# Decay rows of the second block's attention: from one-hot matmuls in the scores to a broadcast and a GpSimd add

## The chip, the cores and the metric

The kernel runs on one core of one Trainium2 chip. The metric is device time in microseconds (us) of one execution, as the median of several. The trace that is read below is of one profiled execution of the kernel before.

## What is computed

Two transformer blocks are run one after the other on 256 positions of width 2048, all in float32. The change lies in the second block, in its forgetting attention, with 8 heads of 128 columns and 272 rows (16 meta tokens and the 256 positions). Cut to that part, the reference is:

```
c = cumsum(log_sigmoid(f_logit), axis=1)        # one decay row of 272 numbers for each head
s = einsum('bqhd,bkhd->bhqk', q, k) * scale
bias = c[query] - c[key]
s = where(query >= key, s + bias, -inf)
o = softmax(s) @ v
```

So each score gets the decay of its query added, and that of its key taken away, and keys behind the query are shut out. The kernel works with the negated sum, so that the key's part is added as a row and the query's part as a column.

## The kernel before

**Weights.** All big products are matmuls with the weights as the still operand. A weight piece of 128 partitions x 1024 numbers goes through a ring of four slots: SyncE (SP) fetches it into `raw` (`piece`, line 550; the DMA is issued on line 553, as soon as VectorE is done with what the slot held), ScalarE (ACT) rounds it to `w_hi` (line 1368, after TensorE has used up the slot's earlier piece), VectorE (DVE) takes the rest to `w_lo` (line 1927), and TensorE (PE) makes three matmuls of each 128x128 tile: low weights by high activations, high by low, high by high (lines 851 to 853). A panel is 8 such pieces (4 in some stages) and gives 512 output columns in four PSUM banks `acc`. Each engine has its own program, written out by hand in the order in which it runs; between the pieces of a panel other work is hung in as hooks: `{4: [softmax_in]}` means behind piece 4.

**The stages around the change.** `f2` projects the forget logits, `u2` (two panels) the pooling input, and `g2` (eight panels) the gates. While `u2` runs, the decay rows are made: ACT takes logs (`f_logs`, lines 1663 to 1669), DVE sums them along the positions (`cumulated`, line 2270, which raises `c_ready`), PE turns them into columns (line 1140), and DVE stores them negated in `cq`. Besides, the rows are split in two parts that the fast matmul form holds, `fx_hi` by ACT (line 1683) and `fx_lo` by DVE (line 2282).

**The attention.** Head h of the attention is hung into panel h of `g2`, so that its steps lie between the panel's matmuls:

- GpSimd (POOL), `stage2`, lines 756 to 763: once the scores of head h-1 are there (`s2_ready`), it fills `e8`, an 8x128 tile whose row h is ones, and copies the queries to `q_st2` (line 761); once the values of head h-1 are turned (`vt2_ready`), it copies the values to `v_st2` (line 763).
- PE behind piece 0, `score`, lines 1148 to 1163: for each of the three tiles in `TILES2` (128 queries by 144 keys, 128 by 272, and 2 by 16) two matmuls of `e8` with `fx_lo` and `fx_hi` spread the head's decay row over the tile's rows in PSUM (line 1159), and a float32 matmul adds the scores (line 1161, which the trace shows as two instructions).
- DVE behind piece 4, `softmax_in`, lines 2288 to 2300: scores plus the query's column plus `mask2`, the causal mask (zero or -1e30) that POOL makes once; then the row maxima (`nm2_ready`).
- ACT behind piece 5: the exponentials. DVE behind piece 6, `softmax_out`: division by the sums (line 2307, `p2_ready`) and a copy of the turned values.
- PE behind piece 2 turns the values (`v_rows`), behind piece 4 the probabilities (`probs_t`, which waits for `p2_ready`), and behind piece 6 makes the head's output (`values`, lines 1189 to 1197).

The first block has an attention of the same build with no decay: there `score` is four float32 matmuls of 128 and 256 columns (line 1032) with nothing between them.

Of the kernel before, what the change touches and what calls it, by code (L numbers as in the profile page):

```python
# [28 lines left out]
P = 128  # L29
# [89 lines left out]
def at_least(eng, sem, value):  # L119

    if isinstance(value, int) and value <= 0:
        return
    eng.wait_ge(sem, value)
# [90 lines left out]
def memory(nc, ctx, A):  # L214
# [100 lines left out]
    x = g_at + 32 * LIVE * 4  # L315
    M.o_hi = put("o_hi", [P, 8 * LIVE], F32R, x)
    M.o_lo = put("o_lo", [P, 8 * LIVE], F32R, x + 8 * LIVE * 4)
    M.e8 = put("head_row", [HEADS, P], F32R, offset=x + 6 * LIVE * 4 + 16)
    M.fx = put("log_f", [HEADS, 2 * ROWS], offset=x + 14 * LIVE * 4 + 16)
    x = (x + 14 * LIVE * 4 + 16 + 2 * ROWS * 4 + 31) // 32 * 32  # L320
    M.ssum = put("sumsq", [P, ROWS], offset=x)
# [12 lines left out]
    M.q_st2 = put("q_staged2", [P, LIVE + 2], offset=z + 6048)  # L334
    M.v_st2 = put("v_staged2", [P, ROWS], offset=z + 7104)
    M.v_rows2 = put("v_rows2", [P, 3 * P], offset=z + 8192)
    M.fx_hi = put("log_f_hi", [HEADS, ROWS], F32R, z + 9728)
    M.fx_lo = put("log_f_lo", [HEADS, ROWS], F32R, z + 10816)


    M.F = put("ffn_act", [P, FC * SEQ], offset=q0)
# [22 lines left out]
    def sem(name):  # L364
        return ctx.enter_context(nc.semaphore(name))
# [49 lines left out]
    M.ssum_done = sem("ssum_done")  # L415
    M.f_ln = sem("f_ln")
    M.c_ready = sem("c_ready")
    M.fxh_ready = sem("fxh_ready")
    M.fxl_ready = sem("fxl_ready")
    M.cq_t = sem("cq_t")  # L420
    M.cq_ready = sem("cq_ready")
    M.q2_ready = sem("q2_ready")
# [123 lines left out]
def sp_program(M, sp):  # L546
# [80 lines left out]
        with sp.Fori(0, job[name].n) as i:  # L627
            panel(job[name], i)
    panel(job["f2"], 0)
    for name in ("u2", "g2", "attn_o"):  # L630
        with sp.Fori(0, job[name].n) as i:
            panel(job[name], i)
    panel(job["pool_w"], 0)
# [38 lines left out]
def pool_program(M, pool):  # L672
# [72 lines left out]

    pool.wait_ge(M.act_ready, M.mk["qkv2"] + 16)
    for row, _, c0, n, rows in TILES2:
        part = M.mask2[0:rows, c0:c0 + n]
        ch.step(pool.memset(part, 0.0))
        ch.step(pool.affine_select(out=part, in_=part, compare_op=ALU.is_ge, fill=NEG,  # L750
                                   base=row, pattern=[[-1, n]], channel_multiplier=1),
                wait=False)
    ch.wait()
    pool.memset(M.v_rows2[:, :], 0.0).then_inc(M.masks_done, 1)

    def stage2(h):

        at_least(pool, M.s2_ready, h)
        pool.wait_ge(M.acc_free[3], job["kv2"].free0[3] + 4)
        pool.tensor_copy(M.e8[:, :], M.ident[0:HEADS, ds(h, 1)].broadcast_to((HEADS, P)))  # L760
        pool.tensor_copy(M.q_st2[:, 0:LIVE], M.qkv[:, ds(h * ROWS + LIVE0, LIVE)]).then_inc(M.q2_ready, 1)
        at_least(pool, M.vt2_ready, h)
        pool.tensor_copy(M.v_st2[:, :], M.qkv[:, ds((16 + h) * ROWS, ROWS)]).then_inc(M.v2_ready, 1)

    stage2(0)
    with pool.Fori(0, HEADS - 1) as i:
# [54 lines left out]
def pe_program(M, pe):  # L821
# [324 lines left out]
    def unit2(h, k_off):  # L1146

        def score():
            pe.wait_ge(M.q2_ready, h + 1)
            if isinstance(h, int) and h == 0:  # L1150
                pe.wait_ge(M.cq_ready, 1)
                pe.wait_ge(M.fxl_ready, 1)
            else:
                pe.wait_ge(M.pt2_a, h)
                pe.wait_ge(M.pt2_d, h)
            for row, x, _, n, rows in TILES2:
                wide = n if rows < P else ROWS
                for fx in (M.fx_lo, M.fx_hi):
                    pe.matmul(M.X[0:rows, x:x + wide], M.e8[:, 0:rows], fx[:, 0:wide],
                              start=fx is M.fx_lo and rows == P, stop=False, skip_group_check=True)  # L1160
                ins = pe.matmul(M.X[0:rows, x:x + n], M.q_st2[:, row - LIVE0:row - LIVE0 + rows],
                                M.qkv[:, ds(k_off, n)], start=False, stop=True, skip_group_check=True)
            ins.then_inc(M.s2_ready, 1)

        def v_rows():
            pe.wait_ge(M.v2_ready, h + 1)
            at_least(pe, M.vr2_ready, h)
            for t in range(2):
                transpose(M.Y[:, t * P:(t + 1) * P], M.v_st2[:, t * P:(t + 1) * P])
            transpose(M.Y[0:META, 2 * P:3 * P], M.v_st2[:, 2 * P:ROWS]).then_inc(M.vt2_ready, 1)  # L1170

        def probs_t():
            pe.wait_ge(M.p2_ready, h + 1)
            pr, t1 = M.prob2, FIRST
            transpose(M.X[:, 0:P], pr[:, 0:P])
            transpose(M.X[:, P:2 * P], pr[:, t1:t1 + P])
            transpose(M.X[0:META, 2 * P:3 * P], pr[:, P:FIRST])
            transpose(M.X[0:META, 3 * P:3 * P + 2], pr[0:2, t1 + ROWS:t1 + ROWS + META], 2)
            transpose(M.X[:, 512:512 + P], pr[:, t1 + P:t1 + 2 * P])
            transpose(M.X[0:META, 512 + P:512 + 2 * P], pr[:, t1 + 2 * P:t1 + ROWS]).then_inc(M.pt2_ready, 1)  # L1180

        def values():
            pe.wait_ge(M.pt2_a, h + 1)
            pe.wait_ge(M.pt2_d, h + 1)
            pe.wait_ge(M.vr2_ready, h + 1)
            at_least(pe, M.o2_done, h)
            vr, pt = M.v_rows2, M.probT2
            z = 512
            pe.matmul(M.Y[:, z + 2:z + LIVE], vr[:, 0:P], pt[:, 0:2 * P], start=True, stop=False,
                      skip_group_check=True)  # L1190
            pe.matmul(M.Y[:, z + 2:z + 2 + P], vr[0:META, P:2 * P], pt[0:META, 2 * P:3 * P], start=False, stop=False,
                      skip_group_check=True)
            pe.matmul(M.Y[:, z:z + 2], vr[0:META, 0:P], pt[0:META, 3 * P:3 * P + 2], start=False, stop=False,
                      skip_group_check=True)
            pe.matmul(M.Y[:, z + 2 + P:z + LIVE], vr[:, P:2 * P], pt[:, 3 * P + 2:4 * P + 2], start=False, stop=False,
                      skip_group_check=True)
            pe.matmul(M.Y[:, z + 2 + P:z + LIVE], vr[0:META, 2 * P:3 * P], pt[0:META, 4 * P + 2:5 * P + 2],
                      start=False, stop=True, skip_group_check=True).then_inc(M.o2_ready, 1)

        return {0: [score], 2: [v_rows], 4: [probs_t], 6: [values]}  # L1200
# [140 lines left out]
def act_program(M, act):  # L1341
# [336 lines left out]

    panel(u2, 0, {2: [f_stored, f_logs]})

    def log_f_hi():
        act.wait_ge(M.c_ready, 1)
        act.activation(M.fx_hi[:, :], M.fx[:, ROWS:2 * ROWS], ACT.Copy).then_inc(M.fxh_ready, 1)

    panel(u2, 1, {2: [u_stored(0)], 3: [log_f_hi]})

    def exps2(h):
        def go():
# [29 lines left out]
    ao, pw, ao3, po, o2 = job["attn_o"], job["pool_w"], job["attn_o3"], job["pool_o"], job["out2"]  # L1718

    def o_done(c):  # L1720
        act.wait_ge(M.o2_done, c + 1)

    oh = pairs(4, "attn_o", lambda c: M.qkv[:, c * ROWS:c * ROWS + LIVE],
# [190 lines left out]
def dve_program(M, dve):  # L1914
# [362 lines left out]
        dve.wait_ge(M.cq_ready, 1)  # L2277

    panel(u2, 0, {4: [cumulated]})
    def log_f_lo():  # L2280
        dve.wait_ge(M.fxh_ready, 1)
        dve.tensor_tensor(M.fx_lo[:, :], M.fx[:, ROWS:2 * ROWS], M.fx_hi[:, :].bitcast(FP32), ALU.subtract
                          ).then_inc(M.fxl_ready, 1)

    panel(u2, 1, {5: [log_f_lo], 7: [c_columns]})

    def hooks2(h):
        def softmax_in():
            dve.wait_ge(M.s2_ready, h + 1)
            at_least(dve, M.pt2_ready, h)  # L2290
            if isinstance(h, int):
                dve.wait_ge(M.masks_done, 1)
            for t, (_, x, p, n, rows) in enumerate(TILES2):
                ch.step(stt(M.prob2[0:rows, p:p + n], M.X[0:rows, x:x + n], M.cq[0:rows, ds(8 * t + h, 1)],
                            M.mask2[0:rows, p:p + n], ALU.add, ALU.add), wait=False)
            ch.wait()
            for t, (_, x, p, n, rows) in enumerate(TILES2):
                ins = dve.tensor_reduce(M.nmax[0:rows, t:t + 1], M.prob2[0:rows, p:p + n], AX.X, ALU.max,
                                        negate=True)
            ins.then_inc(M.nm2_ready, 1)  # L2300

        def softmax_out():
            dve.wait_ge(M.e2_ready, h + 1)
            ch.step(dve.reciprocal(M.rinv[:, 0:3], M.sums[:, 0:3]))
            for t, (_, x, p, n, rows) in enumerate(TILES2):
                part = M.prob2[0:rows, p:p + n]
                ins = dve.tensor_scalar(part, part, M.rinv[0:rows, t:t + 1], 0.0, ALU.mult, ALU.add)
            ins.then_inc(M.p2_ready, 1)
            dve.wait_ge(M.vt2_ready, h + 1)
            at_least(dve, M.o2_ready, h)  # L2310
            dve.tensor_copy(M.v_rows2[:, 0:2 * P], M.Y[:, 0:2 * P])
            dve.tensor_copy(M.v_rows2[0:META, 2 * P:3 * P], M.Y[0:META, 2 * P:3 * P]).then_inc(M.vr2_ready, 1)

        def probs_d():
            dve.wait_ge(M.pt2_ready, h + 1)
            at_least(dve, M.o2_ready, h)
            dve.tensor_copy(M.probT2[:, 3 * P + 2:4 * P + 2], M.X[:, 512:512 + P])
            dve.tensor_copy(M.probT2[0:META, 4 * P + 2:5 * P + 2], M.X[0:META, 512 + P:512 + 2 * P]
                            ).then_inc(M.pt2_d, 1)

        return {4: [softmax_in], 6: [softmax_out], 7: [probs_d]}
# [222 lines left out]
```

## Time and profile before

| what | value |
|---|---|
| median of 3 runs | 2012.47 us (2012.29 to 2013.76) |
| profiled execution: its span, first to last instruction | 2009.9 us |
| what a timed run has beyond that span | 2.4 to 3.9 us |
| TensorE busy | 98% of the span |
| TensorE weight loads, VectorE, ScalarE, GpSimd busy | 94%, 64%, 49%, 7% |
| mean granted TensorE clock | 0.998 of full speed |
| DMA | 391.79 MB, mean 195 GB/s |

The trace has the span of the profiled execution and not its time, so that a change of the span is carried to the median as it is. TensorE's busy time is no measure of how well it works, since its instructions overlap; the chain of waits tells what one of them adds. That chain follows the work that ended last back to the start, and it lies on TensorE for 90% of the span.

### The profile page before, as it was taken

To read this page: it belongs to the slowest core of one execution; us is meant where nothing else is said; L and a number is where in the kernel's file an instruction comes from. 1 tells how busy PE (TensorE), PEld (TensorE's weight loads), DVE (VectorE), ACT (ScalarE), POOL (GpSimd) and SP (SyncE) were. 2 spreads that over 40 slices of the span, in tenths; PEclk is the share of its full clock that TensorE was granted. 3 is DMA by queue.
4 is the path that set the end of the run, shared out by engine and by line. 5 is a ranking of instruction groups with operands and counts; after the bars stand their busy time and mean duration, and the time that the engine had idled before them with its cause. 6 is when DMAs were issued, how large, how long until landed. Compare 5 with 4: busy or idle time off the path is not lost.

```text
span 2009.9 us, 39463 instructions
## 1 busy us (share of the span) xinstructions
PE 1976.9 (98%) x15382; PEld 1885.0 (94%) x15382; DVE 1288.2 (64%) x1667; ACT 985.3 (49%) x1430; POOL 139.4 (7%) x148
## 2 busy tenths in 40 slices
PE   6999999999999999999999999999999999999998
PEld 5999999999999999999999999999999999988886
DVE  6776788775677544444457754776776777665455
ACT  4344456555645444444445454645444544444444
POOL 0000000000002000000004211000100000000000
PEclk9999999999999999999999999999999999999999
DMA  9987866565555665555554565366566656665553
GB/s 349 375 299 264 280 220 200 167 213 163 161 168 161 186 174 171 164 156 152 148 154 147 199 200 167 116 202 192 170 189 207 188 169 203 209 203 188 189 195 138
DMA packets 188106, 391.79 MB, mean 195 GB/s; under 512 B 11955, under 2 KB 17632, under 8 KB 185568
## 3 DMA queue, kind: packets, MB, share of 16 engines
q1 hardware_dynamic: 186992, 388.03, 60.1%
q10 hardware_dynamic: 1024, 2.51, 0.4%
q8 instruction: 63, 1.03, 0.2%
q14 instruction: 27, 0.22, 0.0%
HBM read 388.39 MB, written 2.10 MB: 194 GB/s over the span
## 4 chain that ended last, share of the span: by engine, by line
PE 90%; DVE 5%; DMA 2%; ACT 2%; issue 1%; SPq 0%; DVEq 0%; ACTq 0%
PE acc L851 20%; PE acc L853 20%; PE acc L852 19%; PE acc L1304 2%; PE acc L1306 2%; PE acc L1305 2%; PE psum_y L852 2%; PE psum_x L852 2%; PE psum_x L853 2%; PE psum_y L851 2%; PE psum_y L853 2%; PE psum_x L851 2%; DVE w_lo L1927 2%; DMA raw<-in_w_in 1%; ACT w_hi L1368 1%; PE psum_y L1304 1%
## 5 line engine op out<-in xcount | busy, mean ns | idle before, releaser
L1927 DVE TENSOR_TENSOR w_lo<-raw,w_hi 128x1024 fp32r<-128x1024 f32 (+1 forms) x644 | 811.1, 1272 | 608.6 <-ACT w_hi L1368 606.4
L1368 ACT ACTIVATE w_hi<-raw 128x1024 fp32r<-128x1024 f32 (+1 forms) x644 | 671.4, 1049 | 781.6 <-PE acc L853 479.3
L851 PE MATMUL acc<-act_hi,w_lo 128*128 128x258 f32 (+2 forms) x3360 | 947.9, 282 | 5.4 <-DVE store L2060 1.3
L853 PE MATMUL acc<-act_hi,w_hi 128*128 128x258 f32 (+2 forms) x3360 | 936.1, 279 | 0.0
L852 PE MATMUL acc<-act_lo,w_hi 128*128 128x258 f32 (+2 forms) x3360 | 935.9, 279 | 0.0
L851 PEld LDWEIGHTS acc<-act_hi,w_lo 128*128 128x128 f32 x3360 | 630.9, 188 | 14.8 <-issue 11.2
L852 PEld LDWEIGHTS acc<-act_lo,w_hi 128*128 128x128 f32 x3360 | 631.0, 188 | 0.6 <-issue 0.5
L853 PEld LDWEIGHTS acc<-act_hi,w_hi 128*128 128x128 f32 x3360 | 631.0, 188 | 0.0
L851 PE MATMUL psum_x<-act_hi,w_lo 128*128 128x258 f32 x352 | 97.8, 278 | 0.0
L852 PE MATMUL psum_x<-act_lo,w_hi 128*128 128x258 f32 x352 | 97.6, 277 | 0.0
L852 PE MATMUL psum_y<-act_lo,w_hi 128*128 128x258 f32 x352 | 97.6, 277 | 0.0
L851 PE MATMUL psum_y<-act_hi,w_lo 128*128 128x258 f32 x352 | 97.5, 277 | 0.0
L853 PE MATMUL psum_x<-act_hi,w_hi 128*128 128x258 f32 x352 | 97.3, 277 | 0.0
L853 PE MATMUL psum_y<-act_hi,w_hi 128*128 128x258 f32 x352 | 97.3, 276 | 0.0
L812 POOL TENSOR_TENSOR ffn_act<-gelu_gate,conv_val 128x1024 f32 x11 | 35.2, 3203 | 503.1 <-DVE conv_val L1921 503.1
L1304 PE MATMUL acc<-w_hi,down_lo 128*128 128x512 f32 x168 | 66.2, 394 | 0.0
L851 PEld LDWEIGHTS psum_x<-act_hi,w_lo 128*128 128x128 f32 x352 | 65.9, 187 | 0.1
L853 PEld LDWEIGHTS psum_x<-act_hi,w_hi 128*128 128x128 f32 x352 | 66.1, 188 | 0.0
L853 PEld LDWEIGHTS psum_y<-act_hi,w_hi 128*128 128x128 f32 x352 | 66.0, 188 | 0.0
L852 PEld LDWEIGHTS psum_x<-act_lo,w_hi 128*128 128x128 f32 x352 | 66.0, 187 | 0.0
L852 PEld LDWEIGHTS psum_y<-act_lo,w_hi 128*128 128x128 f32 x352 | 66.0, 187 | 0.0
L851 PEld LDWEIGHTS psum_y<-act_hi,w_lo 128*128 128x128 f32 x352 | 65.9, 187 | 0.0
(336 smaller groups left out, 2359.4 us busy)
## 6 DMA issues: line engine op xcount, KB each, us to landing
raw<-in_w_in SPq DMA_DIRECT2D x272, 512.0 KB, 3.7
raw<-in_w_ffn_up SPq DMA_DIRECT2D x176, 512.0 KB, 4.5
raw<-in_w_ffn_down SPq DMA_DIRECT2D x88, 512.0 KB, 3.6
ada_w<-in_w_ada SPq DMA_DIRECT2D x64, 512.0 KB, 10.8
raw<-in_w_out SPq DMA_DIRECT2D x64, 512.0 KB, 4.3
ada_x<-in_w_ada SPq DMA_DIRECT2D x16, 1024.0 KB, 5.9
raw<-in_w_attn_o SPq DMA_DIRECT2D x16, 512.0 KB, 3.8
raw<-in_w_pool_o SPq DMA_DIRECT2D x16, 512.0 KB, 4.4
```

What stands on the lines that cost most here:

```text
L812: pool.tensor_tensor(M.F[:, ds(i * 4 * SEQ, 4 * SEQ)], M.gg[:, :], M.vt[:, :], ALU.mult).then_inc(M.F_ready, 1)
L851: pe.matmul(out, w_lo, a_hi, start=c == 0, stop=False)
L852: pe.matmul(out, w_hi, a_lo, start=False, stop=False)
L853: ins = pe.matmul(out, w_hi, a_hi, start=False, stop=last)
L1304: pe.matmul(out, d_lo, w_hi, start=start, stop=False)
L1305: pe.matmul(out, d_hi, w_lo, start=False, stop=False)
L1306: ins = pe.matmul(out, d_hi, w_hi, start=False, stop=False)
L1368: act.activation(M.hi[s][:, 0:job.width], M.raw[s][:, 0:job.width], ACT.Copy).then_inc(M.hi_ready[s], 1)
L1927: dve.tensor_tensor(M.lo[s][:, 0:job.width], M.raw[s][:, 0:job.width], M.hi[s][:, 0:job.width].bitcast(FP32), ALU.subtract).then_inc(M.lo_ ...
```

## The change

The decay rows no longer go through TensorE. SP writes the eight rows (8 x 272 numbers) to a buffer in HBM and reads them back as one broadcast, 2176 numbers to each of the 128 partitions (`c_all`, 1088 KB). For each head POOL adds the head's part of it to the causal mask, which now lies in `causal2`, and writes the sum to `mask2` with three adds (`decay_mask`). `softmax_in` reads `mask2` as before, but waits for the sum of its own head. The matmuls of line 1159, the one-hot tile `e8` and the split into `fx_hi` and `fx_lo` are gone. The diff, cut to its core:

```diff
-    M.e8 = put("head_row", [HEADS, P], F32R, offset=x + 6 * LIVE * 4 + 16)
+    M.c_all = put("c_broadcast", [P, HEADS * ROWS], offset=x + 5 * LIVE * 4 + 24)
...
+    M.causal2 = put("causal2", [P, FIRST + ROWS + META], offset=z + 9728)
...
+    def decay_rows():
+        sp.wait_ge(M.c_ready, 1)
+        sp.dma_start(M.c_rows_hbm[0, :, :], M.fx[:, ROWS:2 * ROWS]).then_inc(M.c_out, 16)
+
+    def decay_broadcast():
+        sp.wait_ge(M.c_out, 16)
+        sp.dma_start(M.c_all[:, :], M.c_rows_hbm.rearrange("a h r -> a (h r)").broadcast_to((P, HEADS * ROWS))
+                     ).then_inc(M.c_all_in, 16)
+
+    panel(job["u2"], 0)
+    panel(job["u2"], 1, {4: [decay_rows], 6: [decay_broadcast]})
...
+    def decay_mask(h):
+
+        pool.wait_ge(M.c_all_in, 16)
+        for _, _, c0, n, rows in TILES2:
+            ins = pool.tensor_tensor(M.mask2[0:rows, c0:c0 + n], M.causal2[0:rows, c0:c0 + n],
+                                     M.c_all[0:rows, ds(h * ROWS, n)], ALU.add)
+        ins.then_inc(M.masks_done, 1)
+
     def stage2(h):
 
-        at_least(pool, M.s2_ready, h)
+        at_least(pool, M.nm2_ready, h)
         pool.wait_ge(M.acc_free[3], job["kv2"].free0[3] + 4)
-        pool.tensor_copy(M.e8[:, :], M.ident[0:HEADS, ds(h, 1)].broadcast_to((HEADS, P)))
         pool.tensor_copy(M.q_st2[:, 0:LIVE], M.qkv[:, ds(h * ROWS + LIVE0, LIVE)]).then_inc(M.q2_ready, 1)
         at_least(pool, M.vt2_ready, h)
         pool.tensor_copy(M.v_st2[:, :], M.qkv[:, ds((16 + h) * ROWS, ROWS)]).then_inc(M.v2_ready, 1)
+        decay_mask(h)
...
             if isinstance(h, int) and h == 0:
                 pe.wait_ge(M.cq_ready, 1)
-                pe.wait_ge(M.fxl_ready, 1)
...
             for row, x, _, n, rows in TILES2:
-                wide = n if rows < P else ROWS
-                for fx in (M.fx_lo, M.fx_hi):
-                    pe.matmul(M.X[0:rows, x:x + wide], M.e8[:, 0:rows], fx[:, 0:wide],
-                              start=fx is M.fx_lo and rows == P, stop=False, skip_group_check=True)
                 ins = pe.matmul(M.X[0:rows, x:x + n], M.q_st2[:, row - LIVE0:row - LIVE0 + rows],
-                                M.qkv[:, ds(k_off, n)], start=False, stop=True, skip_group_check=True)
+                                M.qkv[:, ds(k_off, n)], start=True, stop=True)
...
     def o_done(c):
+        act.wait_ge(M.masks_done, HEADS)
         act.wait_ge(M.o2_done, c + 1)
...
-            if isinstance(h, int):
-                dve.wait_ge(M.masks_done, 1)
+            dve.wait_ge(M.masks_done, h + 1)
```

On TensorE, this is the program from the end of piece 0 of a `g2` panel to the start of piece 1, in the kernel before; `head_row` is `e8`.

```order
L853 MATMUL acc<-act_hi,w_hi_53 128x258
L1149 REGISTER_ALU
L1159 MATMUL psum_x<-log_f_lo,head_row 128x272 [waits pt2_d,pt2_a,q2_ready]
L1159 MATMUL psum_x<-log_f_hi,head_row 128x272
L1161 ISA
L1161 MATMUL psum_x<-qkv,q_staged_145 128x144
L1161 MATMUL psum_x<-qkv,q_staged_145 128x272
L1159 MATMUL psum_x<-log_f_lo,head_row 2x16
L1159 MATMUL psum_x<-log_f_hi,head_row 2x16
L1161 MATMUL psum_x<-qkv,q_staged_145 2x16
```

The pair of line 1159 in front of the 272-key tile reads like the first pair and is not shown again. The same place of the changed kernel, where line 1176 is the old 1161:

```order
L1176 MATMUL psum_x<-qkv,q_staged_145 128x144
L1176 MATMUL psum_x<-qkv,q_staged_145 128x272
L1176 MATMUL psum_x<-qkv,q_staged_145 2x16
```

Six of the nine matmuls are gone, and the three that stay follow each other.

On GpSimd, this is the loop that prepares the heads, before the change:

```order
L760 ISA [waits acc_free3,s2_ready]
L760 COPY head_row<-ident 8x128
L761 ISA
L761 COPY q_staged_145<-qkv 128x258
L763 ISA [waits vt2_ready]
L763 COPY v_staged_146<-qkv 128x272
```

The same loop in the changed kernel, where `causal_148` is the causal mask and `mask_144` what `softmax_in` reads:

```order
L780 ISA [waits acc_free3,nm2_ready]
L780 COPY q_staged_145<-qkv 128x258
L782 ISA [waits vt2_ready]
L782 COPY v_staged_146<-qkv 128x272
L772 ISA [waits c_all_in]
L772 TENSOR_TENSOR mask_144<-causal_148,c_broadcast 128x144
L772 TENSOR_TENSOR mask_144<-causal_148,c_broadcast 128x272
L772 TENSOR_TENSOR mask_144<-causal_148,c_broadcast 2x16
```

One small copy goes, three adds come behind the copy of the values, and the loop starts on the maxima of the head before instead of its scores.

## Rows read from the trace of the kernel before

**Rows 1.** The page: busy time of each engine, and the chain that ended last by engine.
```profile
PE 1976.9 (98%) x15382; PEld 1885.0 (94%) x15382; DVE 1288.2 (64%) x1667; ACT 985.3 (49%) x1430; POOL 139.4 (7%) x148
...
PE 90%; DVE 5%; DMA 2%; ACT 2%; issue 1%; SPq 0%; DVEq 0%; ACTq 0%
```

**Rows 2.** Who waited for whom, PE, 780 to 1080 us: total, times, longest (us).
```profile
PE acc L851 <- ACT qkv L1640: 0.7, 1, 0.7
```

**Rows 3.** Chain of waits, panel 1 of g2, the score block: start us, us, what.
```profile
871.81 0.44 PE psum_x L1159 x2
872.26 0.44 PE psum_x L1161 x2
872.70 0.44 PE psum_x L1159 x2
873.14 0.66 PE psum_x L1161 x2
873.80 0.12 PE psum_x L1159 x2
873.92 0.13 PE psum_x L1161 x2
874.05 0.31 PE acc L851
```

**Rows 4.** Line 1159: count, ns min/median/max, first and last start, forms.
```profile
L1159 PE MATMUL psum_x<-log_f_lo,head_row x24: 166/387/392, 844.0 to 1040.5; 8*128 8x272 f32 x16, 8*2 8x16 f32 x8
```

**Rows 5.** First block's score: chain of waits at 403 us, and all of line 1032.
```profile
403.69 1.31 PE psum_x L1032 x8
...
L1032 PE MATMUL psum_x<-store,q_staged x64: 270/328/382, 375.0 to 568.9; 128*128 128x128 f32 x32, 128*128 128x256 f32 x32
```

**Rows 6.** Chain of waits, panel 1 of g2, the turning of the values and behind it.
```profile
879.81 0.33 PE psum_y L866 x3
880.14 0.12 PE acc L851
```

**Rows 7.** Timeline of panel 1 of g2, VectorE, then TensorE: start us, us, instruction [idle].
```profile
874.21 0.91 DVE L1921 SCALAR_TENSOR_TENSOR prob<-psum_x,c_q,mask 128x144 f32<-128x144 f32 x3
...
881.00 1.23 DVE L1927 TENSOR_TENSOR w_lo<-raw,w_hi 128x1024 fp32r<-128x1024 f32 x1 [1.56 <-ACT w_hi L1368]
...
882.35 0.70 DVE L2307 TENSOR_SCALAR prob<-prob,rinv 128x144 f32<-128x144 f32 x3
...
885.54 0.96 PE L866 MATMUL psum_x<-ident,prob 128*128 128x128 f32 x6
```

**Rows 8.** GpSimd: timeline of panel 1 of g2, and its adds of line 738.
```profile
880.32 0.41 POOL L763 COPY v_staged<-qkv 128x272 f32 x1 [5.47 <-PE psum_y L866]
...
L738 POOL TENSOR_TENSOR sumsq<-sumsq,squares x24: 742/772/1575, 601.3 to 1229.8; 128x272 f32<-128x272 f32 x12, 128x258 f32<-128x258 f32 x12
```

**Rows 9.** Timeline behind the attention: a VectorE subtraction under a GpSimd add.
```profile
1061.44 3.95 DVE L2330 TENSOR_TENSOR o_lo<-qkv,o_hi 128x258 fp32r<-128x258 f32 x1
...
1061.31 3.80 POOL L779 TENSOR_TENSOR pool_a<-u 128x2168 f32<-128x2168 f32 x1
```

**Rows 10.** Timeline of u2 (DVE, ACT), and DMA issues of the page (median us to landing).
```profile
797.98 0.71 DVE L2270 TENSOR_TENSOR_SCAN log_f<-ones,rstd_tmp 8x272 f32<-8x272 f32 x1
...
808.54 1.23 DVE L1927 TENSOR_TENSOR w_lo<-raw,w_hi 128x1024 fp32r<-128x1024 f32 x1 [1.81 <-ACT w_hi L1368]
...
814.62 1.23 DVE L1927 TENSOR_TENSOR w_lo<-raw,w_hi 128x1024 fp32r<-128x1024 f32 x1 [1.81 <-ACT w_hi L1368]
...
828.72 1.06 ACT L1368 ACTIVATE w_hi<-raw 128x1024 fp32r<-128x1024 f32 x1 [1.98 <-PE acc L853]
...
out<-y_out SPq DMA_DIRECT2D x8, 256.0 KB, 2.2
...
post_gain_rows<-in_ffn_post_g SPq DMA_DIRECT2D x1, 1024.0 KB, 5.9
```

**Rows 11.** A panel of g2: us, busy PE, PEld, DVE, ACT, POOL, PEclk, DMA share, GB/s.
```profile
870.00:897.00 27.00, 27.00 (x218) 25.12 (x217) 13.18 (x22) 11.47 (x20) 1.04 (x3) 1.00 0.51 148
```

More of the change, by code:

```diff
@@ L336, in memory @@
     M.v_rows2 = put("v_rows2", [P, 3 * P], offset=z + 8192)
-    M.fx_hi = put("log_f_hi", [HEADS, ROWS], F32R, z + 9728)
-    M.fx_lo = put("log_f_lo", [HEADS, ROWS], F32R, z + 10816)
+    M.causal2 = put("causal2", [P, FIRST + ROWS + META], offset=z + 9728)
     M.F = put("ffn_act", [P, FC * SEQ], offset=q0)
@@ L417, in memory @@
     M.c_ready = sem("c_ready")
-    M.fxh_ready = sem("fxh_ready")
-    M.fxl_ready = sem("fxl_ready")
+    M.c_all_in = sem("c_all_in")
+    M.c_out = sem("c_out")
+    M.c_rows_hbm = nc.dram_tensor("decay_rows", (1, HEADS, ROWS), FP32).ap()
     M.cq_t = sem("cq_t")
@@ L629, in sp_program @@
     panel(job["f2"], 0)
-    for name in ("u2", "g2", "attn_o"):
+    def decay_rows():
[7 more added lines that the diff above has]
+    panel(job["u2"], 1, {4: [decay_rows], 6: [decay_broadcast]})
+    for name in ("g2", "attn_o"):
         with sp.Fori(0, job[name].n) as i:
@@ L747, in pool_program @@
     for row, _, c0, n, rows in TILES2:
-        part = M.mask2[0:rows, c0:c0 + n]
+        part = M.causal2[0:rows, c0:c0 + n]
         ch.step(pool.memset(part, 0.0))
@@ L753, in pool_program @@
     ch.wait()
-    pool.memset(M.v_rows2[:, :], 0.0).then_inc(M.masks_done, 1)
+    pool.memset(M.v_rows2[:, :], 0.0)
+    def decay_mask(h):
[4 more added lines that the diff above has]
+        ins.then_inc(M.masks_done, 1)
     def stage2(h):
-        at_least(pool, M.s2_ready, h)
+        at_least(pool, M.nm2_ready, h)
         pool.wait_ge(M.acc_free[3], job["kv2"].free0[3] + 4)
-        pool.tensor_copy(M.e8[:, :], M.ident[0:HEADS, ds(h, 1)].broadcast_to((HEADS, P)))
         pool.tensor_copy(M.q_st2[:, 0:LIVE], M.qkv[:, ds(h * ROWS + LIVE0, LIVE)]).then_inc(M.q2_ready, 1)
@@ L1679, in act_program @@
     panel(u2, 0, {2: [f_stored, f_logs]})
[L1681 to L1685, printed above, removed]
+    panel(u2, 1, {2: [u_stored(0)]})
     def exps2(h):
@@ L2279, in dve_program @@
     panel(u2, 0, {4: [cumulated]})
[L2280 to L2285, printed above, removed]
+    panel(u2, 1, {7: [c_columns]})
     def hooks2(h):
```

## The prediction, made before the changed kernel ran

> **What bounds the kernel now.** Four views, in this order. The page says that TensorE is busy for 98% of the span, and that the chain of work that ended last lies on it for 90% [rows 1]. A busy TensorE can still be one that stands in waits, so the second view is its waits between 780 and 1080 us, the stages u2 and g2 in which the whole change lies: one wait of 0.7 us in 300 us [rows 2]. So in these stages TensorE runs from matmul to matmul, and what is taken from its queue is taken from the time, as long as nobody becomes late who is now in time. The third view is the chain of waits through one score block, which tells what each group adds to the path [rows 3]; the fourth is the timelines of the engines that TensorE waits for there [rows 7 to 10]. ScalarE and VectorE are busy for 11.47 and 13.18 of the 27 us of a g2 panel, and the DMA engines for 0.51 of it, at a granted clock of 1.00, that is at the 2.4 GHz level [rows 11]. None of them is near to becoming the bound when a panel gets one or two us shorter.
>
> **What TensorE loses.** The block of a head is seven entries of the chain [rows 3]: 0.44 (pair of one-hot matmuls), 0.44 (144-key scores), 0.44 (pair), 0.66 (272-key scores), 0.12 (small pair), 0.13 (16-key scores) and 0.31 (first matmul of the next piece), together 2.54 us. The one-hot matmuls number 24 of the low part and as many of the high part, in 8 heads [rows 4]. What goes with them:
>
> - The three pairs themselves: 0.44 + 0.44 + 0.12 = 1.00 us for each head.
> - The two big score matmuls get cheaper too. In the first block the same kind of float32 matmul stands with no 8-row matmul between: 8 instructions (64 in 8 units, half of 128 and half of 256 columns, two for each matmul) take 1.31 us [rows 5]. That is two matmuls of 128 and two of 256 columns, 768 columns in all, or 1.71 ns a column. At this price 144 + 272 columns cost 0.71 us, where they now cost 0.44 + 0.66 = 1.10. The 0.39 us between is about 0.2 us at each of the two places where an operand of 8 rows gives way to one of 128 rows. Where both sides have 128 rows, no such step is seen: three turnings of values, the last into 16 columns, take 0.33, 0.11 each, and the matmul behind them 0.12 [rows 6].
> - The 16-key matmul I leave at 0.13 and the entry behind it at 0.31. The entry could fall to 0.12 as behind the turnings [rows 6], but the matmul in front is short and may not hide the next weight load; the nearest row is its own, so I keep that.
>
> New block: 0.71 + 0.13 + 0.31 = 1.15 us; saved: 2.54 - 1.15 = 1.39 us a head, 8 x 1.39 = 11.1 us. Bounds: the pairs alone give 8 x 1.00 = 8.0 us; if the last entry falls to 0.12 and the 16-key matmul hides whole, 1.39 + 0.19 + 0.13 = 1.71, or 13.7 us.
>
> The profiled span of 2009.9 would become 1998.8. The timed runs lie 2.4 to 3.9 us above that span, and the median of 2012.47 becomes 2012.47 - 11.1 = **2001.4 us**.
>
> A rule speaks against a sum this large: the Trainium skill, "TensorE: Matmul & The Clock Gate", Back-to-back issue gap, puts the gap of a matmul at N / 2.4 + 2.5 ns for N columns, with an issue floor of about 25 ns. By that the six matmuls cost 4 x 0.116 + 2 x 0.025 = 0.51 us a head, an estimate, and the sum would be 4.1 us, or 2008.4. The main matmuls of 258 columns agree with it (0.12 us in the chain [rows 6]), the one-hot pairs don't (0.44 for two of 272 columns [rows 3]). The trace's figure stands in the sum, and what would make it shrink to the columns is rival 1.
>
> **What the others get.**
>
> *The broadcast.* c_ready comes with the scan that ends at 798.7 [rows 10]. SP is at piece 4 of the second u2 panel when VectorE has finished that panel's piece 0, at 809.8, so the wait in decay_rows costs nothing. The 8.5 KB go out then; the nearest rows are the stores of 256 KB that land after 2.2 us [rows 10]. The broadcast follows the issue of piece 6 at 815.9, 6 us later, so that its wait is over as well; if it isn't, SP stands with piece 7 and the g2 pieces behind it. The 1088 KB are nearest to the broadcast of the gains, 1024 KB in 5.9 us [rows 10]: landed at about 822. Piece 7 is issued one piece (3.04 us) after 815.9 and shares the engines with it for about 3 us. ScalarE takes piece 7 up at 828.72, and what it waits for there is TensorE, not the transfer [rows 10]. So about 6 us of delay are covered, and behind ScalarE there are three further pieces of TensorE's work in the ring. I cost it at nothing; if a transfer came 10 us late, a few us would be lost, once.
>
> *GpSimd.* For head 0 the three adds wait for the broadcast and run at about 822; the first score block is at 844.0 [rows 4]. For head h+1 they come behind the copy of the values, which ends at 880.7 in panel 1 [rows 8], and softmax_in needs them about 21 us later. An add of 258 or 272 columns takes 0.74 to 1.58 us [rows 8]; with a smaller and a tiny one, 1.5 us for the three if nobody is in the way. That queue now starts on the maxima, so behind softmax_in, whose first half takes 0.91 us [rows 7]; the queries that it copies are wanted by TensorE a panel later. Cost: nothing by itself.
>
> *VectorE.* It is where the adds can hurt. A GpSimd add and a VectorE subtraction with two SBUF operands shut each other out: under an add of 3.80 us a subtraction of 258 columns took 3.95 [rows 9]. The new adds fall at 880.7 to 882.2, on the subtraction at 881.00 and the scaling at 882.35, which ends at 883.05 and releases the turning of the probabilities; TensorE comes to that at 885.54 [rows 7]. So 2.5 us are spare. All of this moves 1.4 us ahead together, since the pieces in between are timed by TensorE. Even one after the other, the 2.05 us of VectorE from 881.00 to 883.05 and 1.5 of GpSimd end at 884.6: 0.9 us are left. Cost: nothing. The split of the decay rows that goes (a ScalarE and a VectorE instruction) was not on the path.
>
> *The new waits.* softmax_in waits for a mask that is ready 20 us before; ScalarE's wait for the eighth mask stands in panel 7, and that mask is made in panel 6. Nothing is late next.
>
> **The rivals.** A difference within 0.2% (4 us) is no change that a measurement of this kernel can tell.
>
> 1. *The steps stay (chance 0.07).* The 0.2 us before each float32 group come from something else than the 8 rows (the change from the fast form to float32, say), and the pairs' own steps move into what is left. Then only streamed columns go: 4 matmuls at 0.13 (272 columns by the 0.12 of 258) and the small pair at 0.12, 0.64 a head, 5.1 us: 2007.4. For it: in the block every big group of line 1161 stands behind the 8-row kind, so the block can't tell them apart. Against it: the first block's float32 matmuls at 1.71 ns a column, and the turnings behind a fast matmul, with no step [rows 5, 6].
> 2. *GpSimd shuts VectorE out of the softmax, slower (0.06).* If each of the adds takes the longest 1.58 us seen [rows 8] and VectorE gives way to all three, the scaling ends up to 4.7 us late, 2.2 beyond what is spare, in the 7 panels that have adds: 15.4 us lost, 11.1 gained, 2016.8. It decides from 2.5 + 11.1 / 7 = 4.1 us of delay on. For it: the exclusion is real [rows 9], and here GpSimd meets the chain in each panel. Against it: three adds have to come to their worst, and the small tiles are half and a tenth of that size. The Trainium skill, "SBUF — State Buffer", two separate sides, calls the shared port pair an exclusive lock held for the whole instruction; by that rule a delay is as long as the add, no longer, and the rows agree (3.95 under 3.80).
> 3. *The broadcast is slow (0.04).* All partitions read the same 8.5 KB. If it took 20 us instead of 6, pieces 7 and 0 would come to ScalarE some 8 us late; the ring covers most of it, 2 to 5 us would be lost: 2003 to 2007.
> 4. *The change doesn't do what it says (0.03):* the matmuls go, but the panel is held by another chain, so that the time stays at 2012. The busy times of half a panel [rows 11] and the missing waits [rows 2] speak against it.
>
> **How the numbers follow.** The forecast with its bounds, 8.0 to 13.7 us saved, gets 0.80, rival 1 0.07, rival 2 0.06, rival 3 0.04, rival 4 0.03. The range of 8 in 10 reaches from the upper bound, 2012.47 - 13.7 = 1998.8, to the lower one, 2012.47 - 8.0 = 2004.5, and a little into rival 3: 2005.0. Faster by over 4 us are the forecast and rivals 1 and 3, less 0.01 for a late end of these: 0.90. Within 4 us lie rival 4, that 0.01 and a third of rival 2, where the adds eat most of the gain: 0.06. The rest of rival 2 is slower: 0.04.
>
> **What would show it.** Right: the chain of the changed kernel has, between piece 0 and piece 1, some 0.24 to 0.28 us for the first score matmul, 0.45 to 0.50 for the second, 0.1 for the third, 0.3 behind them; panels of 26.4 us where they take 27.8 now (seven of them and 1.9 us of a block lie between the first and the last start [rows 4]); no TensorE wait in u2 and g2 above 1 us. The broadcast lands by 825. The scaling of line 2307 ends 1 to 2.5 us before the turning of the probabilities. Wrong: 0.44 and 0.66 stay for the score matmuls (rival 1); TensorE waits for VectorE's prob in each panel (rival 2); ScalarE waits for raw around 829 (rival 3).

## The result, and the profile after

The changed kernel takes 1999.33 us (median of 4 runs, 1998.59 to 2000.42), the kernel before beside it 2012.38 (2011.57 to 2013.76): a ratio of 0.9932, interval 0.9921 to 0.9944. That is 13.0 us less, where 11.1 had been forecast and 2001.4 us; carried to the 2012.47 of the forecast, the ratio gives 1998.8, the lower end of the range (1998.8 to 2005.0). The profiled run is the slowest of the four, with 2000.42 us and a span of 1998.6. Each timed run lies 1.8 to 1.9 us above its own span; the 2.4 to 3.9 us of the table before held other runs against the span of the profiled one.

The chain of waits of the changed kernel through the score block of panel 1, to be held against [rows 3]:

```profile
871.81 0.84 PE psum_x L1176 x6
872.64 0.32 PE acc L871
```

Three score matmuls in 0.84 us and the first main matmul behind them in 0.32: 1.15 us from 871.81 to 872.96, where seven entries took 2.54. The block of the next panel begins at 898.23 in the same chain, 26.42 us later. TensorE's waits between 780 and 1080 us are what they were in [rows 2]:

```profile
PE acc L871 <- ACT qkv L1655: 0.7, 1, 0.7
```

What GpSimd does for it, in its timeline (head 0, then panel 1), and the DMA issue on the page:

```profile
824.81 2.38 POOL L772 TENSOR_TENSOR mask<-causal,c_broadcast 128x144 f32<-128x144 f32 x3 [36.92 <-DMA c_broadcast<-decay_rows]
...
879.30 2.38 POOL L772 TENSOR_TENSOR mask<-causal,c_broadcast 128x144 f32<-128x144 f32 x3
```

```profile
c_broadcast<-decay_rows SPq DMA_DIRECT2D x1, 1088.0 KB, 7.1
```

And VectorE beside the second of the adds, with TensorE's turning of the probabilities, which waits for the scaling of line 2314:

```profile
879.61 1.27 DVE L1939 TENSOR_TENSOR w_lo<-raw,w_hi 128x1024 fp32r<-128x1024 f32 x1 [1.56 <-ACT w_hi L1383]
...
881.00 1.01 DVE L2314 TENSOR_SCALAR prob<-prob,rinv 128x144 f32<-128x144 f32 x3
...
884.15 0.96 PE L886 MATMUL psum_x<-ident,prob 128*128 128x128 f32 x6
```

The adds meet VectorE in each panel, as forecast. Three adds take 2.38 us and not 1.5, the scaling 1.01 instead of 0.70, and it ends at 882.01, still 2.1 us ahead of the turning.

So the attention gained what was forecast, and something else gained as well. It lies in the up stage of the feed-forward part, whose code the change doesn't touch. TensorE's waits there, 1290 to 1780 us of the kernel before:

```profile
PE acc L851 <- DVE w_lo L1927: 0.7, 2, 0.4
```

and 1280 to 1770 us of the changed one:

```profile
PE acc L871 <- DVE w_lo L1939: 0.2, 1, 0.2
```

These count long waits only. The table below shows the whole of it. Its columns are worked out from the chain of waits and from GpSimd's timeline of each profile: the start of head 0's score block; the time from there to GpSimd's first copy of the pooling (the attention); from there to GpSimd's first multiplication in the up stage; from the first multiplication to the eleventh (ten pairs of up panels); and the span.

| kernel | head 0 at | attention | to up | ten pairs | span |
|---|---|---|---|---|---|
| before | 844.03 | 216.71 | 261.09 | 443.82 | 2009.9 |
| before again (e1) | 847.47 | 216.71 | 261.03 | 443.82 | 2013.2 |
| changed | 845.42 | 205.57 | 260.36 | 443.05 | 1998.6 |
| changed again (e2) | 844.77 | 205.57 | 260.90 | 443.05 | 1998.5 |
| changed again (e11) | 846.16 | 205.57 | 260.67 | 443.04 | 1999.7 |

The attention gives 11.14 us in each profile, ten pairs of up panels 0.77, and the stretch ahead of them 0.1 to 0.7. The first column is scatter: head 0's block starts between 843.6 and 847.5 us in the 14 profiles of this study, though the change has nothing ahead of u2.

Part of that scatter can be read from the granted clock. TensorE runs without a wait from 490 to 496 us, and the clock falls there for a while in some executions (columns as in [rows 11]). The kernel before, then the changed kernel, then the kernel before once more (e1):

```profile
490.00:496.00 6.00, 6.00 (x54) 6.00 (x55) 3.58 (x8) 2.70 (x4) 0.00 (x0) 1.00 0.20 74
```

```profile
490.00:496.00 6.00, 6.00 (x40) 6.00 (x40) 3.02 (x7) 1.95 (x2) 0.00 (x0) 0.72 0.08 29
```

```profile
490.00:496.00 6.00, 6.00 (x30) 6.00 (x30) 2.35 (x7) 0.00 (x0) 0.00 (x0) 0.51 0.21 74
```

At 1.00, the 2.4 GHz level, 54 matmuls fall into these 6 us; at a mean of 0.72, 40; at 0.51, that is at the 1.2 GHz level nearly throughout, 30. The changed kernel's profile lost 0.28 x 6 = 1.7 us there that the profile of before didn't lose. The difference of the two spans, 11.3 us, is therefore the forecast's number by accident: 11.14 + 0.73 + 0.77, less the 1.39 us by which head 0 came later.

### The profile page after: what moved, and what is told of

It reads as the page before. It is cut to its first block, busy times and chain, and to the rows that moved or that the text cites. A ratio compares the mean times of both kernels' runs of the same rounds, so it can differ in the third digit from the quotient of the medians.

```text
span 1998.6 us, 39350 instructions
## 1 busy us (share of the span) xinstructions
PE 1968.0 (98%) x15334; PEld 1880.8 (94%) x15334; DVE 1290.5 (65%) x1666; ACT 984.8 (49%) x1429; POOL 156.1 (8%) x164
## 3 DMA queue, kind: packets, MB, share of 16 engines
HBM read 389.50 MB, written 2.11 MB: 196 GB/s over the span
## 4 chain that ended last, share of the span: by engine, by line
PE 91%; DVE 4%; ACT 2%; DMA 2%; issue 1%; ACTq 0%; DVEq 0%; SPq 0%
PE acc L871 20%; PE acc L873 20%; PE acc L872 20%; PE acc L1320 2%; PE acc L1319 2%; PE acc L1321 2%; PE psum_x L871 2%; PE psum_y L873 2%; PE psum_y L871 2%; PE psum_x L873 2%; PE psum_y L872 2%; PE psum_x L872 2%; DVE w_lo L1939 2%; DMA raw<-in_w_in 1%; ACT w_hi L1383 1%; PE psum_y L1320 1%
## 5 line engine op out<-in xcount | busy, mean ns | idle before, releaser
L1320 PE MATMUL acc<-w_lo,down_hi 128*128 128x512 f32 x168 | 66.2, 394 | 0.0
```

The costliest lines, as they stand in the source:

```text
L1320: pe.matmul(out, d_hi, w_lo, start=False, stop=False)
```

## The experiments

Theory A: the block pays a step of about 0.2 us at each place where an operand of 8 rows and one of 128 rows follow each other; the change takes these steps and the streamed columns away, the rest is hidden. Its rival: the steps come with the change from the fast form to float32. Theory B, on the surplus: it belongs to single runs; its rival: the changed kernel also takes 1.5 us of waits out of up.

**e1 and e2: both kernels once more, unchanged.**

> The kernel before, once more. Theory (the changed kernel gains 11.1 us in the score blocks of g2 and what it gained beyond that belongs to single runs): 2012.4 us, and of its runs some come out 1 to 2 us lower or higher; in the up stage TensorE's wait for VectorE's w_lo is 0.7 us in some profiles and 0.2 in others. Rival (the changed kernel also takes away 1.5 us of waits in the up stage): every profile of this kernel shows 0.6 to 0.8 us there, and the period of two up panels stays at 44.45 us.

> The changed kernel, once more. Theory (11.1 us from g2, the rest belongs to single runs): 1999 to 2001.3 us over five rounds; the gain of g2 is 11.1 us in the profile whatever the time of the run. Rival (the up stage gives 1.5 to 2 us every time): 1998.6 to 1999.6, the ratio stays at 0.9932, the wait for w_lo in up stays at 0.2 us and the period of two up panels at 44.37 us.

Measured: 2014.65 us (ratio 0.9997, 0.9988 to 1.0007) and 2000.64 us (0.9934, 0.9920 to 0.9947). Theory B falls for the ten pairs: 443.82 and 443.05 us come out again to 0.01 us, so this is the kernel's. For the stretch ahead of them it is open: TensorE's waits in up of e2 are 0.5 us and not 0.2, and of that stretch only 0.2 us is gained; e5 and e10 come back to it.

**e3: the one-hot operands 128 rows high.**

```diff
-M.e8 = put("head_row", [HEADS, P], F32R, ...)
-M.fx_hi = put("log_f_hi", [HEADS, ROWS], F32R, ...)
+M.e8 = put("head_row", [P, P], F32R, ...)
+M.fx_hi = put("log_f_hi", [P, ROWS], F32R, ...)
...
-pool.tensor_copy(M.e8[:, :], M.ident[0:HEADS, ds(h, 1)].broadcast_to((HEADS, P)))
+pool.tensor_copy(M.e8[:, :], M.ident[:, ds(h, 1)].broadcast_to((P, P)))
```

> The kernel before with its three one-hot operands made 128 rows high, the rows beyond 8 filled with zeros; nothing is left out. Theory (the 0.2 us ahead of each one-hot pair and of each big score matmul is paid where the operand goes from 128 rows to 8 and back): the steps go, the pairs fall from 0.44 to about 0.24 us, the score matmuls to 0.25 and 0.46, a block from 2.54 to about 1.65 us, and the kernel to about 2005 us (8 x 0.9 = 7.2 less). Rival (the step is paid where the fast form gives way to float32, whatever the rows): the block stays at 2.4 to 2.6 us and the kernel at 2011 to 2013.

Measured: 2004.52 us (0.9952, 0.9936 to 0.9967), attention 209.80, which is 6.91 us less. The chain of waits of its block:

```profile
871.55 0.27 PE psum_x L1161 x2
871.82 0.25 PE psum_x L1163 x2
872.06 0.25 PE psum_x L1161 x2
872.31 0.46 PE psum_x L1163 x2
872.77 0.03 PE psum_x L1161 x2
872.80 0.13 PE psum_x L1163 x2
872.94 0.31 PE acc L853
```

The same 48 one-hot matmuls with 16 times the rows are cheaper: pairs 0.27 and 0.25 for 0.44, scores 0.25 and 0.46 for 0.44 and 0.66, as theory A had it. At the small tile the step is smaller than theory A says: the pair falls from 0.12 to 0.03, and the 16-key scores stay at 0.13. The rival is out, since the fast form still gives way to float32 here. The 0.31 at the end stays, so it has another cause than the 8 rows.

**e7: one matmul of each pair.**

```diff
-for fx in (M.fx_lo, M.fx_hi):
+for fx in (M.fx_hi,):
```

> The kernel before with one matmul of each one-hot pair, the high part; the low part of the decay sums is left out of the scores. Theory (a pair is two matmuls at the columns' price and one step of about 0.2 us where the 128 rows give way to 8): a block loses 0.12 + 0.12 + about 0.03 = 0.27 us, 2.2 us for eight heads. Rival (each one-hot matmul carries half of the pair's 0.44 us): a block loses 0.22 + 0.22 + 0.06 = 0.50 us, 4.0 us in all.

```profile
872.88 0.32 PE psum_x L1159
873.20 0.44 PE psum_x L1161 x2
873.64 0.32 PE psum_x L1159
873.96 0.66 PE psum_x L1161 x2
```

Attention 214.53: 2.18 us less (forecast 2.2), 2011.23 us in its one run. The chain of waits shows how 0.44 is made up: 0.32 for the first matmul, with its step, and 0.12 for a second. The Trainium skill, "TensorE: Matmul & The Clock Gate", Back-to-back issue gap, puts the gap of an isolated matmul of N columns at N / 2.4 + 2.5 ns, an estimate of 0.116 us for 272 columns, and the second matmul's 0.12 agrees; the first, in the same form, is 0.2 us above it.

**e8: the three pairs first, then the three score matmuls.**

```diff
 for row, x, _, n, rows in TILES2:
     wide = n if rows < P else ROWS
     for fx in (M.fx_lo, M.fx_hi):
         pe.matmul(M.X[0:rows, x:x + wide], M.e8[:, 0:rows], fx[:, 0:wide], ...)
+for row, x, _, n, rows in TILES2:
     ins = pe.matmul(M.X[0:rows, x:x + n], M.q_st2[:, ...], M.qkv[:, ds(k_off, n)], ...)
```

> The kernel before with the three one-hot pairs of a block first and its three score matmuls behind them, the same instructions in another order. Theory (the steps are paid at each change of the operand's rows): one change into the 8 rows and one out of them are left where there were six, two steps of 0.2 us go for sure, and the block falls from 2.54 to 2.0 to 2.15 us, 3 to 4.3 us in all. Rival (each big one-hot pair and each big score matmul carries its price wherever it stands): the block stays at 2.5 to 2.6 us.

```profile
872.78 0.73 PE psum_x L1159 x6
873.51 1.03 PE psum_x L1162 x6
874.54 0.32 PE acc L851
```

2.08 us for the same instructions in another order; attention 212.79, 3.92 us less; 2009.51 us (0.9985, 0.9976 to 0.9995). The six one-hot matmuls have one step of 0.2 us among them, and so have the scores. The price belongs to the change of rows and not to an instruction.

**e4: all that is added, with the one-hot matmuls kept.**

```diff
+panel(job["u2"], 1, {4: [decay_rows], 6: [decay_broadcast]})
...
+        ins = pool.tensor_tensor(M.mask3[0:rows, c0:c0 + n], M.mask2[0:rows, c0:c0 + n],
+                                 M.c_all[0:rows, ds(h * ROWS, n)], ALU.add)
...
+dve.wait_ge(M.masks_done, h + 1)
```

> The kernel before with everything that the change adds (the store and the broadcast of the decay rows, GpSimd's three adds a head into a buffer that nobody reads, the waits for them) and with the one-hot matmuls kept; the result is computed as before. Theory (all that is added is hidden): 2012.4 us within 1 us, the period of two g2 panels unchanged at 27.8 us a panel. Rival (the adds or the broadcast cost something that the missing matmuls paid for): 2014 us or more.

Measured: 2012.64 us (0.9994, 0.9985 to 1.0003), attention 216.74 against 216.71. What the change adds costs nothing that these figures show.

**e6: GpSimd's adds for head 0 alone.**

```diff
+if isinstance(h, int):
     pool.wait_ge(M.c_all_in, 16)
     for _, _, c0, n, rows in TILES2:
         ins = pool.tensor_tensor(M.mask2[...], M.causal2[...], M.c_all[...], ALU.add)
-    ins.then_inc(M.masks_done, 1)
+    ins.then_inc(M.masks_done, 8)
```

> The changed kernel with GpSimd's three adds for head 0 alone; the heads behind it use head 0's decay sums, so the adds of seven heads are left out. Theory (the adds lie beside TensorE's work with about 2 us to spare): no change of the g2 stage, the start of pooling comes as long after the first score block as in the changed kernel, within 0.1 us; the scaling of the probabilities falls from 1.0 back to about 0.7 us and ends earlier without moving TensorE. Rival (the adds still take something of the gain): g2 is 0.5 us or more shorter.

Measured: 2002.19 us (0.9937, 0.9921 to 0.9954), attention 205.56 against 205.57. VectorE's timeline has the scaling back at its old time:

```profile
882.71 0.70 DVE L2315 TENSOR_SCALAR prob<-prob,rinv 128x144 f32<-128x144 f32 x3
```

So the adds cost VectorE 0.31 us a panel and the path nothing.

**e5 and e10: where the up stage gained.** Held against each other, TensorE's matmuls of a pair of up panels differ at one place: from one w_lo matmul to the next matmul it is 0.20 us in the kernel before, and 0.12 in the changed one. That w_lo is made by VectorE under GpSimd's multiplication, and both follow VectorE's conv_in, which takes the input of the convolution from PSUM. In VectorE's timeline of the kernel before (two of the four conv_in of a value panel):

```profile
1404.88 0.43 DVE L2408 TENSOR_TENSOR conv_in<-psum_y,rstd 128x258 f32<-128x258 f32 x1
1405.57 0.43 DVE L2408 TENSOR_TENSOR conv_in<-psum_y,rstd 128x258 f32<-128x258 f32 x1 [0.27 <-DVE conv_in L2408]
```

and the same two in the changed kernel, where they stand close enough to be one row:

```profile
1394.31 1.00 DVE L2415 TENSOR_TENSOR conv_in<-psum_y,rstd 128x258 f32<-128x258 f32 x2
```

The gap is 0.27 us in one and 0.15 in the other. The shapes and operands are the same. VectorE's code ahead of it isn't: the subtraction of the low part is gone, so it is one instruction shorter. So one was put back (e5), and one added to the kernel before (e10); both are a copy that nobody reads:

```diff
+def one_more():
+    dve.tensor_copy(M.tmp2[0:HEADS, :], M.fx[:, ROWS:2 * ROWS])
...
-panel(u2, 1, {7: [c_columns]})
+panel(u2, 1, {5: [one_more], 7: [c_columns]})
```

> The changed kernel with one more VectorE instruction (a copy of 8x272 that nobody reads) in the place where the subtraction for the low part stood. In the up stage the gap ahead of VectorE's fourth conv_in of a panel was 0.27 us in all kernels with the one-hot matmuls and 0.15 in the changed one, and VectorE's code in front of it is one instruction shorter there. Theory (the gap hangs on where the instruction lies in VectorE's code): the 0.27 comes back, TensorE's first w_lo matmul of a pair of up panels starts 0.08 us late again, the period of two panels is 44.45 us, and up as a whole is 0.8 us longer than in the changed kernel, with g2 as in it. Rival (the shorter gap comes from the time at which up is reached, or from GpSimd's new code): 0.15 and 44.37 us stay.

> The kernel before with one more VectorE instruction (the copy of 8x272 that nobody reads) behind the subtraction for the low part. Theory (the longer gap in the up stage stands at a fixed place of VectorE's code, which one instruction more moves by one): the 0.27 us stands ahead of the third conv_in of a panel or at another instruction, and no longer ahead of the fourth. Rival (it hangs on the fourth conv_in itself, whose place doesn't matter): 0.15, 0.15, 0.27 as in the kernel before.

VectorE's timeline of e5:

```profile
1394.86 0.43 DVE L2418 TENSOR_TENSOR conv_in<-psum_y,rstd 128x258 f32<-128x258 f32 x1
1395.56 0.43 DVE L2418 TENSOR_TENSOR conv_in<-psum_y,rstd 128x258 f32<-128x258 f32 x1 [0.27 <-DVE conv_in L2418]
```

and of e10:

```profile
1407.18 1.00 DVE L2411 TENSOR_TENSOR conv_in<-psum_y,rstd 128x258 f32<-128x258 f32 x2
```

e5 has as many instructions on VectorE as the kernel before, the long gap and 443.82 us for the ten pairs (2002.07 us, 0.9941, 0.9924 to 0.9957; attention 205.57 as in the changed kernel). e10 has one more than the kernel before, the short gap and 443.05 us (2013.28 us in its one run; attention 216.71). Over the kernels of the study it holds without exception: the long gap with as many instructions as the kernel before (e1, e3, e4, e5, e7, e8, e9), the short one with one fewer (changed, e2, e6, e11) or one more (e10, e12). The length of VectorE's code ahead of the instruction decides. What lies behind that no row shows.

The stretch ahead of the ten pairs has a part of it too. In its only turn the long gap is 0.51 us, in all eight profiles that have it, and the short one again 0.15 in the other six; the kernel before:

```profile
1315.67 0.43 DVE L2408 TENSOR_TENSOR conv_in<-psum_y,rstd 128x258 f32<-128x258 f32 x1
1316.61 0.43 DVE L2408 TENSOR_TENSOR conv_in<-psum_y,rstd 128x258 f32<-128x258 f32 x1 [0.51 <-DVE conv_in L2408]
```

That stretch by itself scatters (260.40 with the long gap in e3, 260.90 with the short one in e2), since TensorE's waits at the first pair differ from one execution to the next. Together with the ten pairs it does not overlap: 704.3 to 705.5 us in the eight profiles, 703.4 to 704.0 in the six, 1.3 us apart on average.

The expectation of e10 named a move to another conv_in; in e10 the gap stands at none of the four.

**e9, e11 and e12: the same step elsewhere.** If it is the rows, a head's products of values and probabilities pay too, for three of the five have 16 rows. The chain of waits of the changed kernel:

```profile
890.67 0.43 PE psum_y L1204 x2
891.10 0.41 PE psum_y L1206 x2
891.51 0.12 PE psum_y L1208 x2
891.63 0.42 PE psum_y L1210 x2
892.05 0.41 PE psum_y L1212 x2
892.46 0.32 PE acc L871
```

Lines 1206, 1210 and 1212 all stream 128 columns and take 0.41 or 0.42 us, though 256 columns of line 1204 take 0.43. e9 makes all five 128 rows high; GpSimd clears probT once.

```diff
-pe.matmul(M.Y[:, ...], vr[0:META, P:2 * P], pt[0:META, 2 * P:3 * P], ...)
+pe.matmul(M.Y[:, ...], vr[:, P:2 * P], pt[:, 2 * P:3 * P], ...)
...
+pool.memset(M.probT2[:, :], 0.0).then_inc(M.masks_done, 1)
...
-dve.wait_ge(M.masks_done, h + 1)
+dve.wait_ge(M.masks_done, h + 2)
```

> The changed kernel with the three 16-row products of values and probabilities made 128 rows high: the rows beyond 16 are zero in probT or in v_rows, so that nothing is left out; GpSimd clears probT once. In the changed kernel a head's five products take 0.43, 0.41, 0.12, 0.42 and 0.41 us, 1.79 in all. Theory (a step of 0.2 us wherever the rows of the operand change, here 128 to 16 three times and back): 0.43, 0.22, 0.03 to 0.12, 0.22 and 0.22, 1.1 to 1.2 us, 0.6 to 0.7 less a head, 4.7 to 5.5 us in all, about 1995 us, which beats both kernels. Rival (the step belongs to the fast one-hot form in front of float32 alone): these products, float32 throughout, stay at 1.75 to 1.8 us and the kernel at 1999 to 2001.

> The changed kernel beside the two above on the same chip, as the measure for the widened values: 1998.5 to 2001.5 us by the runs so far, and g2 11.14 us shorter than before. The profile is the third of this kernel: in up the wait at the first pair may be anything from 0.1 to 0.5 us, the period of two panels 44.37 us.

```profile
889.14 0.43 PE psum_y L1205 x2
889.57 0.22 PE psum_y L1207 x2
889.79 0.12 PE psum_y L1209 x2
889.91 0.33 PE psum_y L1211 x2
890.24 0.22 PE psum_y L1213 x2
890.46 0.12 PE acc L872
```

Measured: 1996.5 us (0.9915, 0.9902 to 0.9929), the changed kernel beside it 2001.85 (0.9937, 0.9924 to 0.9951); attention 200.36, another 5.21 us less. The changed kernel beside it lies 0.35 us above the 2001.5 that had been expected of it. The chain has 2.11 us in the changed kernel and 1.44 here. The products alone fall to 1.32, not to the 1.1 to 1.2 expected, and the step out at the end, 0.32 to 0.12, was not in the expectation. The fourth product keeps 0.33 us of its 0.42: it stands behind one of two columns. The wait for h + 2 brings a register instruction into VectorE's loop, so that its code is as long as before the change, and the long gap is back: ten pairs in 443.80. e12 adds one more, the copy of e5:

> The changed kernel with the widened values and one more VectorE instruction (the copy of 8x272 that nobody reads). Widening the values had brought a register instruction into VectorE's loop over heads, and the gap ahead of the fourth conv_in was 0.27 us again. Theory (the gap stands at one place of VectorE's code, so that one instruction more or less takes it off the fourth conv_in): 0.15 us there, the period of two up panels 44.37 us, and from the first pair of up panels on 0.8 to 1.6 us less than with the widened values alone; g2 as there. The time would be about 1995.5 us. Rival (shorter code as such, or the new GpSimd code, took the gap away): 0.27, 44.45 us and the time of the widened values, 1996.5.

Measured: 1994.86 us (0.9914, 0.9901 to 0.9928), the short gap, 443.04 us for the ten pairs, attention 200.35. This is the lowest median of the study; that it beats e9 is read from these columns, since the timed runs of the two overlap and come from two chips.

## Why the prediction came out as it did

- **TensorE's block.** Right, in size too: 1.15 us forecast and measured, 11.1 us against 11.14. Its reason, the change of rows, is shown by e3, e7 and e8 and again by e9: 0.17 to 0.20 us at each of the four changes at the large tiles of a block, 0.09 and nothing at the two of the small one. Rival 1 would have left e3 and e8 at the old block. By the rule that the prediction weighs against its sum, the Trainium skill, "TensorE: Matmul & The Clock Gate", Back-to-back issue gap, 4.1 us would have gone, an estimate; the measured 11.14 decides for the row of the trace.
- **The last entry of the block** was left at 0.31, and it is 0.31 to 0.32. Since e3 keeps it with 128 rows throughout, what it pays stays open; like the fourth product of e9 it stands behind a short matmul.
- **The broadcast.** It was issued at 817.7 and not at 815.9, and landed at 824.8, not at about 822, after 7.1 us and not 5.9. TensorE has no new wait: e4 has it all at no cost. Rival 3 is out.
- **GpSimd's adds.** The sizes were wrong, the verdict right. The add of 272 columns takes 1.75 us in each head where the shortest of such adds was 0.74 [rows 8], for a subtraction of VectorE's falls in it; GpSimd gives way, and VectorE loses 0.04 us on that subtraction and 0.31 on the scaling. Rival 2 had the delay fall on VectorE whole. The Trainium skill, "SBUF — State Buffer", two separate sides, makes the port pair an exclusive lock; the 1.0 us by which the add is longer fits it, with GpSimd as the one that waits: in panel 1 the subtraction starts at 879.61 and this add at 879.76. Towards the first add the rows differ from a full lock: that add ends at 879.79, 0.18 us after the subtraction's start, and the subtraction is only 0.04 us longer.
- **The split that goes, and "Nothing is late next."** Nothing was late; the step that failed is a term put at nothing. The prediction costed the removed VectorE instruction at nothing because it "was not on the path", and so had all stages behind the attention move ahead unchanged. The instruction isn't on the path, but VectorE's code is one shorter without it, and 500 us later the gap ahead of the fourth conv_in is 0.12 us shorter. TensorE gets 0.08 to 0.11 us of that in each of nine pairs and nothing in the tenth, whose gap is 0.15 in every profile: 0.77 us in all. Ahead of them 0.1 to 0.7 more were gained, of which the first turn's gap, 0.15 for 0.51, is a part and the rest differs from one execution to the next. e5, e10 and e12 show that the length of the code does it.
- **The sum.** 11.14 + 0.77 + 0.1 to 0.7 = 12.0 to 12.6 of the 13.0 measured, whose interval is 11.3 to 15.9 us. The remaining 0.4 to 1.0 us can't be told from the scatter of head 0's start, 3.9 us over 14 profiles, and their cause stays open. What makes the clock fall at 490 us in one execution and not in another is open too.
- **The edge of the range.** 1998.8 was worked out from a last entry of 0.12 us and a 16-key matmul that hides whole. Neither happened (0.32, and 0.84 for the three scores as forecast with 0.13), so that the time came out near that edge is chance.

## What to carry to other kernels

Read a short matmul's cost from the chain of waits, group by group, and where it exceeds its columns look at the rows of its neighbours: matmuls of equal height behind each other, by padding with zeros or by order, were worth about 0.2 us at each change between large matmuls here, more than the padding costs. A change of an engine's code moves all code behind it, and here that alone changed a gap 500 us later, so a difference of some tenths of a per cent in a stage that nobody touched can be real; put an instruction that does nothing in its place before explaining it. And take the gain stage by stage from the profiles: the attention came out the same to 0.03 us in repeated profiles, while the spans differed by up to 3.3.

## What the runs showed of the hardware that was not expected

- One-hot matmuls with 128 rows are cheaper than with 8: a block of 1.70 us against 2.54, 6.91 us in eight heads.
- A gap of 0.27 or 0.15 us between the same two VectorE instructions, set by the length of the code ahead of them: long with the instructions of the kernel before, short with one fewer or one more. One idle copy made the kernel before 0.77 us faster in its ten pairs of up panels.
- TensorE's granted clock falls to the 1.2 GHz level at about 490 us in some executions of the same kernel and not in others, with TensorE in steady work there: from 490 to 496 us the kernel before has 1.00 in one profile and 0.51 in another, each with 6.00 of 6 us busy, and 54 or 30 matmuls.
